# Low halves of the forget values' weights ahead of an output copy and of four ada sums

## What was changed

VectorE makes the low halves of quarters 20 to 23 directly behind the fourth pair's stick-breaking probabilities, one before `copy_outputs(2)`, two behind it and one behind `copy_gate(1)`; the ada sums 11 to 14 come behind them, where two stood before quarter 20 and two behind quarter 23. ScalarE makes the high half of quarter 22 ahead of the copies of the turned probabilities instead of behind them.

```diff
@@ scalar engine
             sigmoids(3)
-            hi_quarters(20, 21)
+            hi_quarters(20, 21, 22)
             copy_turned(3)
-            hi_quarters(22, 23)
+            hi_quarters(23)
             act.wait_ge(gate_copied, 2)
@@ vector engine
             mid_steps(10, 11)
             lo_quarters(19, 20)
             break_sticks(3)
+            lo_quarters(20, 21)
             copy_outputs(2)
-            mid_steps(11, 13)
-            lo_quarters(20, 22)
+            lo_quarters(21, 23)
             copy_gate(1)
-            lo_quarters(22, 24)
-            mid_steps(13, 15)
+            lo_quarters(23, 24)
+            mid_steps(11, 15)
             copy_outputs(3)
             mid_steps(15, MID_STEPS)
```

## The program it belongs to

```python
mod = c @ w_ada[layer] + b_ada[layer]
sh1, sc1, gt1, sh2, sc2, gt2 = jnp.split(mod, N_MOD, axis=-1)
h = modulate(rmsnorm(x, g_mix[layer]), sh1, sc1)
proj = h @ w_in[layer]
q_sb, k_sb, v_sb = jnp.split(proj[..., :o_qkv_sb], 3, axis=-1)
q_fx, k_fx, v_fx = jnp.split(proj[..., o_qkv_sb:o_qkv_fox], 3, axis=-1)
...
o_sb = stick_breaking_attention(...)   # 8 heads: w = beta * prod(1 - beta), then w @ v
o_fx = forgetting_attention(...)       # 8 heads: softmax with cumulative log-forget bias
gates = jax.nn.sigmoid(h @ w_gate[layer] + b_gate[layer])
g_sb, g_fx = jnp.split(gates, 2, axis=-1)
merged = g_sb * (o_sb @ w_out_sb[layer]) + g_fx * (o_fx @ w_out_fox[layer])
x = x + gt1[:, None, :] * (merged @ w_o[layer])
h = modulate(rmsnorm(x, g_mlp[layer]), sh2, sc2)
u = jnp.square(jax.nn.relu(h @ w_ff1[layer] + b_ff1[layer]))
x = x + gt2[:, None, :] * (u @ w_ff2[layer] + b_ff2[layer])
return rmsnorm(x, g_final)
```

## The kernel as it stood

| | |
|---|---|
| time, median of 3 runs | 468.97 us (465.04 to 469.4) |
| profiled execution, its own time | 465.24 us |
| span of its slowest core (core 1) | 463.4 us |
| spans of the 8 cores | 457.1 to 463.4 us |
| TensorE matmul busy | 428.5 us, 92% |
| TensorE weight load busy | 341.2 us, 74% |
| VectorE busy | 334.6 us, 72% |
| ScalarE busy | 254.3 us, 55% |
| GpSimd busy | 28.9 us, 6% |
| read from HBM | 96.87 MB, 210 GB/s over the span |

### Profiler output for the unedited kernel

The page is one execution under the profiler, slowest core; times in us unless marked ns, Lnnn a source line. Parts: engine busy times, 40 slices in busy tenths (PEclk is TensorE's granted clock), DMA queues, the critical chain, the costliest instruction groups (busy, mean ns, idle before and its releaser), DMA issues.

```text
span 463.4 us, 5698 instructions; the slowest of 8 cores (457.1 to 463.4 us)
## 1 busy us (share of the span) xinstructions
PE 428.5 (92%) x2241; PEld 341.2 (74%) x2241; DVE 334.6 (72%) x445; ACT 254.3 (55%) x360; POOL 28.9 (6%) x61
## 2 busy tenths in 40 slices
PE   6359999998999998999999999999787999999994
PEld 3238777886888886688877877878565777788994
DVE  1755799986777987489238652549879997879872
ACT  2269572855544353171144443367694998787641
POOL 1001110010001000321100000000000000000000
PEclk9759999999999998999999999999997999999998
DMA  6999352369266275784684211079985999999931
GB/s 176 319 335 322 119 165 91 110 201 289 104 204 201 110 240 199 233 308 132 208 264 157 92 47 45 1 206 322 328 328 186 297 326 309 322 299 338 340 124 47
DMA packets 27783, 97.83 MB, mean 211 GB/s; under 512 B 3458, under 2 KB 3536, under 8 KB 27756
## 3 DMA queue, kind: packets, MB, share of 16 engines
q1 hardware_dynamic: 20444, 72.43, 47.3%
q0 software_dynamic: 6592, 23.71, 15.4%
q10 hardware_dynamic: 720, 1.31, 1.1%
HBM read 96.87 MB, written 0.57 MB: 210 GB/s over the span
## 4 chain that ended last, share of the span: by engine, by line
PE 66%; DVE 13%; ACT 9%; DMA 6%; issue 2%; SPq 2%; ACTq 0%; DVEq 0%
PE ps L453 20%; PE ps L455 19%; PE ps L454 19%; DMA w_raw<-quarters 6%; DVE w_lo L1278 5%; ACT w_hi L891 2%; DVE ada_ring L1262 2%; ACT sq_junk L907 2%; PE ps L606 2%; PE ps L621 2%; SPq L342 1%; PE ps L841 1%; ACT x_in L921 1%; ACT h_hi L915 1%; PE ps L590 1%
## 5 line engine op out<-in xcount | busy, mean ns | idle before, releaser
L1278 DVE TENSOR_TENSOR w_lo<-w_raw,w_hi 128x1024 fp32r<-128x1024 f32 x120 | 141.1, 1220 | 22.2 <-ACT w_hi L891 22.0
L891 ACT ACTIVATE w_hi<-w_raw 128x1024 fp32r<-128x1024 f32 x120 | 121.9, 1054 | 28.4 <-DMA w_raw<-quarters 28.2
L453 PE MATMUL ps<-w_hi,h_hi 128*128 128x512 f32 x192 | 79.1, 412 | 7.0 <-DVE h_lo L1315 5.0
L454 PE MATMUL ps<-w_lo,h_hi 128*128 128x512 f32 x192 | 76.9, 401 | 0.0
L455 PE MATMUL ps<-w_hi,h_lo 128*128 128x512 f32 x192 | 76.7, 400 | 0.0
L453 PEld LDWEIGHTS ps<-w_hi,h_hi 128*128 128x128 f32 x192 | 37.3, 194 | 18.9 <-DVE y_all L1306 5.6
L453 PE MATMUL ps<-h_hi,w_hi 128*128 128x512 f32 x128 | 50.5, 395 | 0.0
L455 PE MATMUL ps<-h_hi,w_lo 128*128 128x512 f32 x128 | 49.9, 390 | 0.0
L454 PE MATMUL ps<-h_lo,w_hi 128*128 128x512 f32 x128 | 49.8, 389 | 0.0
L455 PEld LDWEIGHTS ps<-w_hi,h_lo 128*128 128x128 f32 x192 | 37.3, 194 | 8.2
L454 PEld LDWEIGHTS ps<-w_lo,h_hi 128*128 128x128 f32 x192 | 37.5, 195 | 7.3
(11 more groups left out here) (219 smaller groups left out, 712.6 us busy)
## 6 DMA issues: line engine op xcount, KB each, us to landing
w_raw<-quarters SPq DMA_DIRECT2D x120, 512.0 KB, 6.9
ada_mid<-ada_tiles POOLq DMA_DIRECT2D x16, 512.0 KB, 4.9
ada_late<-ada_tiles POOLq DMA_DIRECT2D x16, 512.0 KB, 5.3
ada_first<-ada_tiles SPq DMA_DIRECT2D x8, 512.0 KB, 10.9
x_in<-x SPq DMA_DIRECT2D x8, 512.0 KB, 20.9
ada_ring<-ada_tiles POOLq DMA_DIRECT2D x8, 512.0 KB, 4.5
gate_bias<-b_gate ACTq DMA_DIRECT2D x4, 256.0 KB, 4.1
c_row<-c POOLq DMA_DIRECT2D x2, 512.0 KB, 6.1
```

The costliest lines, as they stand in the source:

```text
L453: pe.matmul(dst, a[0], b[0], start=start, stop=False)
L454: pe.matmul(dst, a[0], b[1], start=False, stop=False)
L891: A(w_hi[s][:, :], w_raw[s][:, :], ACT.Copy).then_inc(w_hi_made, 1)
L1278: V.tensor_tensor(w_lo[s][:, :], w_raw[s][:, :], w_hi[s][:, :].bitcast(F32), ALU.subtract).then_inc(w_lo_dve, 1)
```

## Expected

TensorE was taken to set the end of the kernel in this stretch, full except for one wait. Terms 0.8 + 1.7 = 2.5 us took 468.97 to about 466.4 us, range 462.3 to 468.9.

## Measured

Slower: a run takes 0.52% more time than it did.

Before, the median of 22 runs is 466.76 us, with the change 469.48 us of 22 runs; the ratio is 1.0052, with a 95% interval of 1.0034 to 1.007. The kernel became slower by about 2.4 us (0.0052 x 466.76) where 2.5 us less were forecast. The medians are over all runs and the ratio is of the fast runs alone, without those in which a whole die ran at a lower clock; hence 2.4 us and not the 2.7 between the medians.

What follows compares the result with a forecast made beforehand.

Steps and rivals of the forecast that it cites:

- the wait of 1.95 us and what stands for it: Before the forget values: TensorE's 1.95 us wait becomes about 1.1 us ahead of the transposes, a gain of 0.8 us.
- the clock: First 4.40 us of the forget values: no drop to mean clock 0.61 behind the shorter wait, 1.7 us gained.
- quarters 21 to 23 in time: At the forget values: these quarters should just be ready; TensorE needs quarter 23 only 18 matmuls after its start.
- the strongest way to a slower kernel: Quarter 22's load lands late, ScalarE delays 23, TensorE waits three times at a falling clock; end near 470.8 us.
- The starting point: Time of the kernel before from which the forecast counted: 468.97 us.
- the ada sums: VectorE's four moved ada sums end some 0.5 us later than before, with slack behind them.
- loads further on are released by TensorE's progress and move with it: Loads after this stretch: they follow TensorE's progress and move with it; no size given.

Runs made afterwards that it cites:

- the second trace: The changed kernel profiled once more with no edit; this execution took 469.14 us, where its first profiled execution took 465.79 us.

## Looking back

### Why the prediction was wrong

**The main cause.** The ada tiles are 512 KB blocks that GpSimd's queue loads and VectorE sums; each sum frees the place for a later tile and so releases its load. The change let TensorE reach the forgetting queries' projection (quarters 24 to 27) 2.35 us earlier, and it made the ada sums end 1.4 to 2.1 us later (two traces), counted from the first transposes. That delayed the loads that those sums release, the last one by 2.5 to 2.7 us. The transfers of the last two ada tiles had nearly ended before when quarter 26 was asked for (the last landed 1.1 us behind that request in the mean); now they run together with the loads of quarters 26 to 28 (it lands 9.2 us behind, 10.1 in the second trace). Those land late, TensorE waits 3.5 to 3.9 us per core instead of 0.7, and in the traced execution of usual length (469.14 us) six of eight cores then ran some microseconds at half the clock. With only those two tiles' loads held back until that projection was done, and the change otherwise whole, the kernel took 463.73 us, 0.68% less than the kernel before (0.43 to 0.93%), instead of 469.48 us, 0.52% more. The same hold in the kernel before gave 0.27%; even with all of that put down to the hold, some 0.9% of the difference of 1.2% is left to the collision. The hold also let a 48 KB load go out ahead of the two tiles, whose part was not measured by itself.

**Right: the wait of 1.95 us and what stands for it.** The prediction said that the low half of quarter 20 would delay the output copy, so that a wait of some 1.1 us would appear ahead of the transposes, and that the start of the forget values would gain 0.8 us. The trace has a wait of 1.12 us there and a gain of 1.07 us.

**Right: the clock.** It said that the shorter wait would not cost the clock, worth 1.7 us. No core of the changed kernel ran at half clock behind the 1.12 us. The drop was worth 1.5 us: in the kernel before, the six cores that had it came to the queries' projection 1.5 us behind the two that did not (101.8 and 100.3 us from the first transposes). Over all eight cores that is 1.1 us.

**Right: quarters 21 to 23 in time.** On core 5 ScalarE waited 3.39 us for the load of quarter 22, until 172.69 us, and VectorE 0.56 us for the high half of 23, and TensorE did not wait. The load that was named as the strongest way to a slower kernel did make ScalarE wait, and it delayed nothing that TensorE needed. The 470.8 us given for that way stood without a sum.

**The starting point.** The forecast counted from 468.97 us, the median of three runs; over 22 runs the kernel before has 466.76. The forecast gain of 2.5 us does not rest on it.

**Mis-sized: the ada sums.** The prediction let the four sums end 0.5 us later "with slack behind them". It saw that their tiles' loads are released by the sums themselves, but not what that costs: the load that the first of them releases was issued at 179.36 us instead of 172.47 on core 5, VectorE then waited 1.53 and 1.49 us for the last two tiles, and the sums ended 2.1 us later in the mean (1.4 in a second trace). VectorE itself had slack. What it releases, the train of 16 late tiles on GpSimd's queue, had next to none. With the first of the four sums taken in an idle time of VectorE instead, these sums ended as early as before, the waits fell to 2.7 us and the ratio was 1.0023, with an interval (0.9995 to 1.0052) that reaches that of the change itself.

**Wrong: "loads further on are released by TensorE's progress and move with it".** This is the step that failed. It is true of the weights' loads and false of the ada tiles' loads, which VectorE's sums release. Two trains of loads ran on one set of DMA engines, and the change pulled one forward and pushed the other back. The distance between the last ada tile's request and that of quarter 26 was 4.1 us in the mean; it became -0.7 us. The kernel before stood just clear of the collision.

The Trainium skill, "DMA: Bandwidth & Descriptors", section "Queues, rings and completion order", says that each DMA engine takes turns, packet by packet, among the queues that have work for it. The traces fit that, though they do not show the single turns. From 222 to 236 us on core 5 the weights' queue had 61.0% and GpSimd's 23.5% of the DMA engines' time before, and 53.2% and 40.4% with the change. The time from quarter 26's request to the use of its data went from 4.1 to 5.9 us, and with GpSimd's two transfers moved away it was 4.2 us.

**Open.** With the output copy also put back ahead of quarter 20 TensorE was 1.13 us further on at the forget values; its trace lost that again in the same projection, yet its median was 467.66 us, between the kernels. How much of the collision comes from TensorE's earlier arrival and how much from the later sums was not separated; in the traces the two moved the requests by 2.3 and 2.5 us. How much of the 5.6 us between the held and the unheld change is waiting and how much is clock is known only for traced executions, not for the median.

### What to carry to other kernels

Before a stage is pulled forward, list every train of loads that runs through the next hundred microseconds and what releases each; those released by another engine do not move with the critical one, and a gap between two trains is a resource that a reordering can spend. When work off the critical path is moved back, cost it by the loads that it releases and not by its own busy time. If a gain shows locally and not in the time, cut both traces at common instructions and compare stretch by stretch: here that put a gain of 2.35 us and a loss of 3.2 to 4.7 us side by side.

### What the runs showed of the hardware

The same wait does not always cost the clock. TensorE's idle time of 1.95 us ahead of the forget values was followed by half clock on 6 of 8 cores in one trace and on 2 of 8 in another with the same instructions up to there. Behind the wait of 1.12 us ahead of the transposes no core lost clock, in four traces of eight cores. In q_fx waits of 2.7 to 3.1 us mostly cost it, but waits of 2.67, 2.79 and 2.87 us on three cores did not. Yet a wait of 2.4 us near 350 us, behind small matmuls for a bias and transposes, came with half clock on every one of the eight cores in all seven traces. So the length of one wait does not settle it, and one near 2 us is priced by a chance and not by a fixed sum. The Trainium skill, "TensorE: Matmul & The Clock Gate", section "What's actually happening", says of the start of a kernel that the number of matmuls which run slow there varies from run to run. No run here looked at the start; in the middle of this kernel it is the number of cores that fell to half clock behind one and the same wait that varied, 6 and 2 of 8.
